# Forgetting attention: three of four low parts of the probabilities computed on GpSimd instead of VectorE

## The diff under test

The subtraction for `p_lo` is done by GpSimd in three of four units and stays on VectorE in every fourth (w = 3, 7, 11, ...). The semaphore `plo_done` becomes two, one for each engine, and whoever waits for low parts (ScalarE before it overwrites `p32`, TensorE before it weighs) waits for both counts. The arithmetic is the same.

```diff
+LO_DVE = 4
+
+def lo_counts(units_done):
+    return units_done - units_done // LO_DVE, units_done // LO_DVE
...
         PW, PM = 2 * NW, 2 * NM
+        LO_P, LO_V = lo_counts(PW)
 
         def wait_split(eng, p, units_done):
-            wait(eng, plo_done, p, PW, max(units_done, 0))
+            by_pool, by_dve = lo_counts(units_done) if units_done > 0 else (0, 0)
+            wait(eng, plo_pool, p, LO_P, by_pool)
+            wait(eng, plo_dve, p, LO_V, by_dve)
...
         @block.gpsimd
...
+                for w in range(PW):
+                    if w % LO_DVE == LO_DVE - 1:
+                        continue
+                    n = ST_UNITS[w % NW][4]
+                    wait(pool, phi_done, p, PW, w + 1)
+                    nc.gpsimd.tensor_tensor(p_lo[:, w % 3, 0:n], p32[:, w % 3, 0:n], p_hi[:, w % 3, 0:n].bitcast(F32),
+                                            ALU.subtract).then_inc(plo_pool, 1)
             over_pairs(pool, pair)
...
         @block.vector
...
                     nc.vector.tensor_copy(p_hi[:, w % 3, 0:n], p32[:, w % 3, 0:n]).then_inc(phi_done, 1)
-                    wait(dve, phi_done, p, PW, w + 1)
-                    nc.vector.tensor_tensor(p_lo[:, w % 3, 0:n], p32[:, w % 3, 0:n],
-                                            p_hi[:, w % 3, 0:n].bitcast(F32), ALU.subtract).then_inc(plo_done, 1)
+                    if w % LO_DVE == LO_DVE - 1:
+                        wait(dve, phi_done, p, PW, w + 1)
+                        nc.vector.tensor_tensor(p_lo[:, w % 3, 0:n], p32[:, w % 3, 0:n],
+                                                p_hi[:, w % 3, 0:n].bitcast(F32), ALU.subtract).then_inc(plo_dve, 1)
```

More of the change, by code:

```diff
@@ L1575, in fox_attention_phase @@
                                                                     sem("mhi_done"), sem("m_done"))
-        st_ready, exp_done, phi_done, plo_done, pv_done = (sem("st_ready"), sem("exp_done"), sem("phi_done"),
-                                                           sem("plo_done"), sem("pv_done"))
+        st_ready, exp_done, phi_done, plo_pool, plo_dve, pv_done = (sem("st_ready"), sem("exp_done"),
+                                                                    sem("phi_done"), sem("plo_pool"),
+                                                                    sem("plo_dve"), sem("pv_done"))
         ln_done, rden_done, o_done = sem("ln_done"), sem("rden_done"), sem("o_done")
```

## The program it belongs to

```python
def block_causal_attention(q, k, v, log_forget_cum=None):   # forgetting attention: with log_forget_cum
    for qs, qe in bounds:
        qb = q[:, :, qs:qe]; kb = k[:, :, :qe]
        s = jnp.einsum("bhqd,bhkd->bhqk", qb, kb) * scale
        s = s + log_forget_cum[:, :, qs:qe, None] - log_forget_cum[:, :, None, :qe]
        p = jax.nn.softmax(jnp.where(mask, s, -jnp.inf), axis=-1)
        outs.append(jnp.einsum("bhqk,bhkd->bhqd", p, v[:, :, :qe]))

o_fox = merge_heads(block_causal_attention(fq, fk, fv, log_f_cum)) @ w_branch_fox
```

## The kernel as it stood

| | |
|---|---|
| median of 3 runs | 2481.95 us (2481.61 to 2488.63) |
| profiled execution | 2481.61 us, span 2479.8 us |
| TensorE busy | 2380.2 us (96%) |
| VectorE busy | 1421.8 us (57%) |
| ScalarE busy | 956.3 us (39%) |
| GpSimd busy | 421.6 us (17%) |
| mean granted TensorE clock | 0.974 of full speed |

### Profiler output for the unedited kernel

The page is one execution under the profiler, slowest core; times in us unless marked ns, Lnnn a source line. Parts: engine busy times, 40 slices in busy tenths (PEclk is TensorE's granted clock), DMA queues, the critical chain, the costliest instruction groups (busy, mean ns, idle before and its releaser), DMA issues. The chain is left out here.

```text
span 2479.8 us, 36640 instructions
## 1 busy us (share of the span) xinstructions
PE 2380.2 (96%) x14064; PEld 2112.5 (85%) x14064; DVE 1421.8 (57%) x2147; ACT 956.3 (39%) x1619; POOL 421.6 (17%) x548
## 2 busy tenths in 40 slices
PE   7999999999999999999999999989989999999999
PEld 7999999999998888977777787778868888887887
DVE  8665555555556576563555554554386666556553
ACT  6333323333434544443343333453353333333331
POOL 0033200000022101101233333332302232000000
PEclk8999999999989999989899999999999999999999
DMA  5466633375421000010111111034514665328552
GB/s 193 135 204 211 205 125 108 132 281 189 163 108 30 27 27 0 27 33 22 34 42 38 38 37 50 18 144 168 189 52 153 226 220 174 128 73 306 204 198 98
DMA packets 132698, 297.99 MB, mean 120 GB/s; under 512 B 10096, under 2 KB 57072, under 8 KB 129216
## 3 DMA queue, kind: packets, MB, share of 16 engines
q1 hardware_dynamic: 132544, 295.88, 34.4%
HBM read 206.99 MB, written 88.72 MB: 119 GB/s over the span
## 5 line engine op out<-in xcount | busy, mean ns | idle before, releaser
L1083 DVE TENSOR_TENSOR f_w_lo<-f_rw,f_w_hi 128x1024 fp32r<-128x1024 f32 x154 | 195.4, 1269 | 219.6 <-ACT f_w_hi L595 219.6
L846 PE MATMUL f_ps<-u_hi,f_w_hi 128*128 128x260 f32 (+1 forms) x1056 | 280.6, 320 | 10.4 <-DVE u_lo L1021 10.2
L846 PE MATMUL f_ps<-u_hi,f_w_lo 128*128 128x260 f32 (+1 forms) x1056 | 280.2, 320 | 0.0
L846 PE MATMUL f_ps<-u_lo,f_w_hi 128*128 128x260 f32 (+1 forms) x1056 | 280.1, 320 | 0.0
L846 PE MATMUL f_ps<-f_far_hi,f_w_hi 128*128 128x260 f32 (+1 forms) x792 | 214.3, 325 | 18.5 <-DVE f_ev L1099 8.7
L595 ACT CAST f_w_hi<-f_rw 128x1024 fp32r<-128x1024 f32 x154 | 160.9, 1046 | 163.4 <-PE f_ps L846 159.6
L846 PE MATMUL f_ps<-f_far_hi,f_w_lo 128*128 128x260 f32 (+1 forms) x792 | 212.9, 324 | 0.0
L846 PE MATMUL f_ps<-f_far_lo,f_w_hi 128*128 128x260 f32 (+1 forms) x792 | 212.8, 323 | 0.0
L846 PEld LDWEIGHTS f_ps<-u_hi,f_w_hi 128*128 128x128 f32 x1056 | 175.9, 190 | 25.8 <-issue 11.4
L846 PEld LDWEIGHTS f_ps<-u_lo,f_w_hi 128*128 128x128 f32 x1056 | 175.9, 189 | 13.9
L846 PEld LDWEIGHTS f_ps<-u_hi,f_w_lo 128*128 128x128 f32 x1056 | 175.6, 189 | 13.9
(11 more groups left out here) (392 smaller groups left out, 5930.6 us busy)
## 6 DMA issues: line engine op xcount, KB each, us to landing
f_rw<-in_gu SPq DMA_DIRECT2D x88, 512.0 KB, 4.2
f_rw<-kept_dsum SPq DMA_DIRECT2D x32, 704.0 KB, 4.7
f_rw<-kept_hid SPq DMA_DIRECT2D x33, 520.0 KB, 5.5
f_rw<-in_down SPq DMA_DIRECT2D x24, 704.0 KB, 4.1
f_rw<-kept_hid SPq DMA_DIRECT2D x33, 512.0 KB, 5.2
h_in<-in_wd SPq DMA_DIRECT2D x11, 1024.0 KB, 6.9
kept_dsum<-h_in SPq DMA_DIRECT2D x44, 256.0 KB, 2.9
h_out<-in_wd SPq DMA_DIRECT2D x11, 1024.0 KB, 7.0
```

Source lines behind the costliest of these rows:

```text
L846: last = nc.tensor.matmul(out[:, b, 0:N], w[:, c], u[:, b * N:(b + 1) * N], start=(j < 3 and k == 0 and i == 0), stop=(k == 3 and i == 2), ...
L1083: nc.vector.tensor_tensor(slot(w_lo, st), src, slot(w_hi, st).bitcast(F32), ALU.subtract).then_inc(wlo_done, 1)
```

## On the chip

Run time went up by 0.54%.

The changed kernel took 2494.56 us (median of 9 runs, 2492.47 to 2498.46) beside 2481.61 us for the kernel before (9 runs, 2476.92 to 2488.63): ratio 1.0054, 95% interval 1.0042 to 1.0066. It is slower by about 13 us, where about 13 us faster was forecast.

A forecast was written before the change was run, and what follows sets the result against it. VectorE was taken as the score loops' limit, TensorE close behind. Three to five of 34 us saved, four times, gave 12 to 20 us; less slower casts, 13 us: predicted 2469 us, range 2456 to 2486.

The forecast's parts named there:

- what limited before: Second head pair's score loop of the forgetting attention: VectorE, busy 31.80 of 34 us, sets the limit, TensorE close behind.
- 10.7 us leave VectorE, which then needs 21.1 us and no longer limits: Each score loop: 28 subtractions cost VectorE 14.3 us, the seven staying 3.6; the loop falls to 29 to 31 us.
- a little back: Score loops: slower casts reduce the gain of 12 to 20 us, which is taken as 13 us; no separate size.
- the other side: Score loops: the engines slow each other, GpSimd's subtraction takes 2.15 us, loops grow about 3 us each, 2494 us; slower: 0.15.

## Looking back

### Why the prediction was wrong

**The main cause.** Moving three of four subtractions to GpSimd did not free VectorE, because here GpSimd's subtraction and VectorE's casts and subtractions between SBUF tiles did not run at the same time. Of the 43.0 us that left VectorE in the four loops, 37.7 came back as longer instructions: casts 37.0 to 64.6 us, weights 16.5 to 20.7, own subtractions 14.3 to 20.2. That this is exclusion and not the new dependence is shown by the kernel before with GpSimd doing the same 21 subtractions a loop on data that nobody waits for: 48 us slower (one run), its casts at 74.4 us. In the changed kernel all 8 casts of 400 columns that began during a GpSimd subtraction ended 0.22 to 0.23 us after it, where those that met none took 0.36 us in all. The Trainium skill has the rule in the page "SBUF — State Buffer", section "SBUF: two separate sides": VectorE and GpSimd share a port pair, held for a whole instruction, and of a GpSimd operation and a VectorE operation in a two-port mode or with two SBUF inputs the one that starts second waits. The trace agrees for those casts; multiplications with one input in PSUM stayed at 0.68 us beside GpSimd, and casts written as reductions at 0.68 us for 512 columns.

**Right: what limited before.** The prediction read VectorE, busy 31.80 of 34 us in a loop, as the limit. A cast made 0.26 us slower for 512 columns, with nothing else changed, made the kernel 18 us slower (2501.16 us beside 2483.12), about the 18.6 us by which its casts grew; a fourth slot for each unit in the kernel before changed nothing (2484.14 us beside 2481.98), so it was not the way of a unit through three slots.

**The step that failed: "10.7 us leave VectorE, which then needs 21.1 us and no longer limits".** Those 21.1 us are the old 31.80 less 10.7, with VectorE's other instructions as long as before. The 10.7 us left each loop, and VectorE was still busy 31.71 us in the second loop after the change, with waits inside its casts in place of the subtractions. The prediction had the slower casts as an item that takes "a little back", with no row for its size; longer instructions took back 37.7 of 43.0 us, casts alone 27.6. The latent attention of the kernel before, where GpSimd subtracts beside the same cast, shows the effect in small:

```profile
L2850 DVE CAST mla_p_hi<-mla_p 128x512 fp32r<-128x512 f32 (+4 forms) x112 | 43.8, 391 | 163.0 <-PE mla_bank L2668 156.0
```

There a cast took 0.39 us on average beside 0.33 for the same sizes in the forgetting attention: VectorE waits 163 us before these casts, and 23 of 112 began while GpSimd subtracted. In the changed loops a cast comes every 1.2 us, and 61 of 112 did.

**Half right: the other side.** The strongest way to a slower kernel was that the two engines slow each other, and its time, 2494 us, is what was measured, by luck, as its mechanism was another: it had GpSimd's subtraction growing to 2.15 us, and in the changed kernel that took 1.36 us on average for 512 columns, as in the latent attention, while VectorE waited; and it had each loop grow by 3 us, where from first to last weighing a loop grew by 1.9 us on average. A GpSimd subtraction of 2.12 us did appear once the cast was a reduction, beside a VectorE subtraction of 0.68 us: either engine can be the one that waits. There it was GpSimd, though its record starts 0.33 us earlier, so the order of the starts in a trace does not always tell which.

**Why it is slower, not just no faster.** With VectorE no less busy, a unit's subtraction of 512 columns now takes 1.36 us where VectorE took 0.69, and the next unit's cast can't hide behind it. TensorE's weight loads waited 18.7 us for low parts from GpSimd, against 5.9 us for those from VectorE. TensorE's granted clock is not the reason: in runs with the same mean clock, 0.974, the kernel before took 2481.1 to 2485.2 us and the changed one 2492.2 to 2494.6. Neither cure alone recovered the 13 us: a cast that does not collide left 2499.05 us, a fourth slot 2490.19 us, both together 2477.85 us, 0.2% under the kernel before, where a fourth slot alone gave no difference (2484.14 us). The stretch of a loop from its 11th to its 28th cast, at full clock, says the same: 17.0 to 17.1 us before, 19.4 to 19.6 after the change, 19.2 to 20.5 with the cast that does not collide, 17.9 to 18.2 with a fourth slot, 17.1 to 17.3 with both. What share of the 13 us belongs to the waits of VectorE and what to the longer way isn't settled: the two feed each other, a fourth slot also came with longer stretches at half clock in three of four loops, and only 7.6 us of the difference between the two profiles lies between the first and the last weighing of the loops.

### To carry to other kernels

Before work is moved from VectorE to GpSimd, look at what VectorE does beside it: here casts between SBUF tiles and operations on two SBUF tiles took turns with GpSimd (a cast of 512 columns went from 0.42 to up to 1.38 us), while casts written as reductions (0.68 us) and multiplications with an operand in PSUM (0.68 us) did not. Count the moved work on both engines, and look in the trace for a VectorE instruction whose duration varies for one shape: a cast that takes 0.42 us here and 1.19 us for fewer columns there is a wait, though no wait is shown. Where a pipeline has few slots, a slower stage can need another slot as well: here the cast that does not collide gave nothing with three slots (2499.05 us) and brought 2477.85 us with four.

### What was not expected of the hardware

A cast written as a maximum over one element takes 0.68 us for 512 columns instead of 0.42, and keeps that time beside GpSimd.

In some loops TensorE's granted clock stayed near half of full, the lower of its two levels, for long at the start. One stretch each of the second loop, in the kernel before, in the kernel before with four slots, and in the changed kernel with four slots and the cast as a reduction:

```profile
888.00:897.00 9.00, 8.21 (x33) 7.15 (x32) 7.87 (x19) 2.60 (x7) 0.00 (x0) 0.62 0.00 0
888.00:905.50 17.50, 17.01 (x51) 14.58 (x52) 14.60 (x33) 6.86 (x14) 0.00 (x0) 0.51 0.01 2
886.00:896.00 10.00, 9.64 (x38) 8.26 (x38) 7.68 (x17) 3.76 (x9) 6.07 (x6) 0.66 0.01 2
```

Of the twelve loops with four slots, two were low for 17 us at the start, two for 14 us and eight for 7 us or less; with three slots no stretch was longer than 10 us. TensorE had idled for parts of a microsecond just ahead, but as much ahead of a long stretch (3.46 us busy of 4) as ahead of a short one (3.49 of 4), so what decides stays open. It costs: in the kernel before with four slots the other three loops were 3.1 to 3.9 us shorter from first to last weighing than the second (28.9 to 29.7 us against 32.8).
